# Filling pieces, a chunk's rounding and two waits moved inside a recurrence

**Profiler page.** The page is one execution under the profiler, slowest core; times in us unless marked ns, Lnnn a source line. Parts: engine busy times, 40 slices in busy tenths (PEclk is TensorE's granted clock), DMA queues, the critical chain, the costliest instruction groups (busy, mean ns, idle before and its releaser), DMA issues.

```text
span 1570.5 us, 21485 instructions
## 1 busy us (share of the span) xinstructions
PE 1533.7 (98%) x7704; PEld 1233.8 (79%) x7704; DVE 904.6 (58%) x1446; ACT 576.7 (37%) x885; POOL 209.8 (13%) x263
## 2 busy tenths in 40 slices
PE   8999999999999999999999999989999999999997
PEld 6876676788888888888788878767788888888885
DVE  6138667465666666333865742445566888887233
ACT  6134466444333333223326413236444232322221
POOL 2557212100000000000003451232100000000000
PEclk9999999999999999999999999999999999999998
DMA  6523112342232333232232341352332222333221
GB/s 214 216 75 101 61 42 88 108 147 94 94 107 86 101 95 113 92 110 73 83 104 101 110 136 41 101 194 88 134 133 95 94 93 93 98 103 119 93 92 72
DMA packets 58244, 164.72 MB, mean 105 GB/s; under 512 B 11952, under 2 KB 12344, under 8 KB 58048
## 3 DMA queue, kind: packets, MB, share of 16 engines
q1 hardware_dynamic: 52928, 158.07, 30.2%
q10 hardware_dynamic: 5248, 5.74, 1.2%
HBM read 148.83 MB, written 14.96 MB: 104 GB/s over the span
## 4 chain that ended last, share of the span: by engine, by line
PE 89%; DVE 4%; ACT 3%; DMA 2%; issue 1%; POOL 0%; SPq 0%; ACTq 0%; DVEq 0%; POOLq 0%
PE banks L1715 26%; PE banks L1717 26%; PE banks L1716 26%; PE banks L1814 2%; PE banks L1825 2%; PE banks L1854 2%; ACT w_hi L797 1%; PE banks L2132 0%; PE banks L2111 0%; DMA X<-in_x 0%; PE banks L2096 0%; PE banks L2123 0%; PE banks L2053 0%; DMA w_raw<-in_w_mix 0%; POOL w_lo L569 0%
## 5 line engine op out<-in xcount | busy, mean ns | idle before, releaser
L1715 PE MATMUL banks<-h_hi,w_hi 128*128 128x512 f32 x1312 | 526.3, 401 | 8.8 <-POOL w_lo L569 4.5
L1717 PE MATMUL banks<-h_hi,w_lo 128*128 128x512 f32 x1312 | 512.0, 390 | 0.0
L1716 PE MATMUL banks<-h_lo,w_hi 128*128 128x512 f32 x1312 | 511.8, 390 | 0.0
L797 ACT ACTIVATE w_hi<-w_raw 128x1024 fp32r<-128x1024 f32 (+1 forms) x226 | 249.3, 1103 | 468.2 <-PE banks L1717 417.3
L1715 PEld LDWEIGHTS banks<-h_hi,w_hi 128*128 128x128 f32 x1312 | 246.6, 188 | 89.6 <-issue 23.7
L1717 PEld LDWEIGHTS banks<-h_hi,w_lo 128*128 128x128 f32 x1312 | 246.5, 188 | 52.6
L1716 PEld LDWEIGHTS banks<-h_lo,w_hi 128*128 128x128 f32 x1312 | 246.8, 188 | 51.2 <-issue 3.1
L561 DVE TENSOR_TENSOR w_lo<-w_raw,w_hi 128x1024 fp32r<-128x1024 f32 (+1 forms) x168 | 217.9, 1297 | 83.9 <-ACT w_hi L797 83.6
L569 POOL TENSOR_TENSOR w_lo<-w_raw,w_hi 128x256 fp32r<-128x256 f32 x232 | 180.6, 810 | 363.0 <-ACT w_hi L797 362.9
L1715 PE MATMUL banks<-act_hi,w_hi 128*128 128x512 f32 x352 | 136.9, 389 | 0.0
L1716 PE MATMUL banks<-act_lo,w_hi 128*128 128x512 f32 x352 | 136.9, 389 | 0.0
(11 more groups left out here) (299 smaller groups left out, 1745.0 us busy)
## 6 DMA issues: line engine op xcount, KB each, us to landing
w_raw<-in_w_up SPq DMA_DIRECT2D x88, 512.0 KB, 3.4
w_raw<-in_w_fill SPq DMA_DIRECT2D x44, 512.0 KB, 3.5
w_raw<-in_w_down SPq DMA_DIRECT2D x32, 704.0 KB, 4.0
late_scratch<-stage SPq DMA_DIRECT2D x44, 256.0 KB, 2.0
w_raw<-in_w_mix SPq DMA_DIRECT2D x16, 512.0 KB, 4.5
sg<-late_scratch SPq DMA_DIRECT2D x16, 512.0 KB, 3.9
w_raw<-in_w_out SPq DMA_DIRECT2D x16, 512.0 KB, 3.5
w_raw<-in_w_in SPq DMA_DIRECT2D x13, 512.0 KB, 3.5
```

The source lines that it names most:

```text
L797: act.activation(w_hi[:, c.slot, 0:kt * P], w_raw[:, c.slot, 0:kt * P], ACT.Copy)\
L1715: pe.matmul(dst, w_h, hi[:, kr, :], start=first and n == 0, stop=False)
L1716: pe.matmul(dst, w_h, lo[:, kr, :], start=False, stop=False)
L1717: mm = pe.matmul(dst, w_l, hi[:, kr, :], start=False, stop=last and n == len(ks) - 1)
```

**Timings so far.**

| | before |
|---|---|
| time, median of 3 runs | 1572.69 us (1570.63 to 1573.17) |
| profiled execution: span | 1570.5 us |
| TensorE (PE) busy | 1533.7 us, 98% |
| VectorE (DVE) busy | 904.6 us, 58% |
| ScalarE (ACT) busy | 576.7 us, 37% |
| GpSimd (POOL) busy | 209.8 us, 13% |
| chain that ended last | PE 89%, DVE 4%, ACT 3%, DMA 2% |
| stretch of the inverses' transfers, 915 to 930 us | PE idle 2.77 us at one place |
| first level's products start | 929.54 us |

**Reference program.**

```python
def gated_delta_rule(q, k, v, g, beta):          # 4 heads, dk = dv = 128, chunks of 64 positions
    ...
    a_mat = beta[..., :, None] * jnp.einsum('nbhid,nbhjd->nbhij', k, k) * dec_strict
    eye = jnp.eye(CHUNK, dtype=jnp.float32)
    rhs = jnp.concatenate([(beta * gam)[..., None] * k, beta[..., None] * v], axis=-1)
    sol = lax.linalg.triangular_solve(a_mat + eye, rhs, left_side=True, lower=True)
    ...
    def step(s, xs):
        w_i, uv_i, p_i, qg_i, kd_i, gl_i = xs
        u = uv_i - jnp.einsum('bhid,bhde->bhie', w_i, s)
        o = jnp.einsum('bhid,bhde->bhie', qg_i, s) + jnp.einsum('bhij,bhje->bhie', p_i, u)
        s = gl_i[..., None, None] * s + jnp.einsum('bhid,bhie->bhde', kd_i, u)
        return s, o
...
        oa = gated_delta_rule(qa, ka, va, g, beta)
        oa = (rmsnorm(oa, gdn_norm_w[l]) * jax.nn.silu(za)).astype(x.dtype).reshape(b_, t_, VAL_A)
        ob = chunk_band_attention(qb, kb, vb, rel_bias[l])
        mix = jax.nn.sigmoid(ga) * (oa @ w_branch_a[l]) + jax.nn.sigmoid(gb) * (ob @ w_branch_b[l])
        x = x + mix @ w_out[l]
```

**Patch.** The plan of filling gains one piece before the levels (`placed`), one piece before the solve (`solve`), and two fewer in the attention (`unit`). SyncE stores the inverses behind the load of chunk 13 of the filling, as before, and issues its eight fetches of them only behind the load of chunk 14. ScalarE serves the third step of `inv` ahead of its own eight fetches instead of behind them. TensorE's wait on the solve's copies is gone (the recurrence's first product still waits on `r_u`, which VectorE gives behind the same copies); its wait on the copies of v moves from ahead of the attention to ahead of the first use of v; and the filling of output step 2 stands between the second and the third head's transposes.

```diff
--- before.py
+++ after.py
@@ -75,8 +75,9 @@
 
 
 FILL2, FILLED2 = fill_plan([("start", 1, 3, 1), ("norm", 8, 2, 1), ("gates", 2, 3, 1), ("rows", 4, 2, 1), ("keys", 4, 2, 1), ("inv", 3, 4, 1),
-                            ("level", 8, 1, 1), ("chunk", 8, 3, 2), ("out", 4, 3, 1), ("turn", 4, 2, 1),
-                            ("unit", 15, 19, 15)])
+                            ("placed", 1, 1, 1), ("level", 8, 1, 1), ("solve", 1, 1, 1),
+                            ("chunk", 8, 3, 2), ("out", 4, 3, 1), ("turn", 4, 2, 1),
+                            ("unit", 15, 17, 15)])
 FILL1, FILLED1 = fill_plan([("start", 1, 3, 1), ("norm", 6, 2, 1), ("turn", 3, 2, 1), ("compress", 5, 1, 1), ("scores", 2, 4, 1),
                             ("unit", 27, 30, 27)])
 assert FILLED1 == PIECES * 2 * DK
@@ -606,11 +607,14 @@
                     sp.dma_start(a16[n * GH * NT:(n + 1) * GH * NT, :, :],
                                  a_dram[at_, :, at_].rearrange("j n i -> n j i")).then_inc(a16_in, 16)
 
-            def place_inverses():
+            def store_inverses():
 
                 sp.wait_ge(sub_step, SUBSTITUTED)
                 sp.dma_start(inv_dram.rearrange("b n t j i -> (b n) (t j i)"),
                              inv16.rearrange("p t j i -> p (t j i)")).then_inc(inv_stored, 16)
+
+            def place_inverses():
+
                 sp.wait_ge(inv_stored, 16)
                 sp.wait_ge(inv_zero, 2)
                 place(sp, x_inv, 0)
@@ -700,7 +704,7 @@
                             sp.wait_ge(consts_in, 16)
                             sp.dma_start(consts[:, EARLY:], t_in["consts"][:, EARLY:]).then_inc(consts_in, 16)
                 elif name == "fill2":
-                    late(name, 1, late2, stage2, {10: fetch_blocks, 13: place_inverses})
+                    late(name, 1, late2, stage2, {10: fetch_blocks, 13: store_inverses, 14: place_inverses})
                 elif name == "mix2":
                     merge(name, 1, lambda: sp.wait_ge(turned[1], 4), "fill2", late2, stage2, 6, sg2)
                 else:
@@ -771,11 +775,13 @@
                 serve("inv", n)
                 mask(n)
             mask(3)
+            serve("placed", 0)
             for k in range(2 * GH):
                 if k < GH:
                     pool.wait_ge(i_bx, k + 1)
                     mask(GH + k)
                 serve("level", k)
+            serve("solve", 0)
             for c in range(NCH):
                 serve("chunk", c)
             for n in range(4):
@@ -1088,18 +1094,19 @@
                 serve("rows", h)
             for h in range(GH):
                 serve("keys", h)
-            for n in range(2):
+            for n in range(3):
                 serve("inv", n)
             act.wait_ge(inv_stored, 16)
             act.wait_ge(inv_zero, 2)
             place(act, y_inv, 1)
-            serve("inv", 2)
+            serve("placed", 0)
 
             for k in range(2 * GH):
                 act.wait_ge(i_bx, k + 1)
                 wait(act, i_pe, corrected(k - 2) if k >= 2 else 0)
                 act.activation(bx[:, k % 2, :, :], bank(BT + k % 2, NT), ACT.Copy).then_inc(i_cp, 1)
                 serve("level", k)
+            serve("solve", 0)
             for h in range(GH):
                 act.wait_ge(r_w, 2 * h + 1)
                 act.activation(w_t[:, h, :, :], bank(BT + h % 2, NT), ACT.Copy).then_inc(r_cp, 1)
@@ -1813,7 +1822,7 @@
             def turn(dst, src, n=P, last=None):
                 return pe.transpose(dst, src, ident[0:n, 0:n])
 
-            def attention(a, q_tile, k_tile, v_tile, first_values, fill):
+            def attention(a, q_tile, k_tile, v_tile, first_values, fill, values_in=None):
                 n = len(a.pairs)
                 for s in range(n + 3):
                     if s < n:
@@ -1840,6 +1849,8 @@
                     if 0 <= u < n:
                         j, _, b = a.pairs[u]
                         pe.wait_ge(a.fetched, 2 * u + 2)
+                        if values_in and u == 0:
+                            pe.wait_ge(*values_in)
                         if u % a.per_tile == 0:
                             wait(pe, a.low, j - 1)
                             if first_values:
@@ -2068,6 +2079,7 @@
 
             for n in range(3):
                 fill("inv", n)
+            fill("placed", 0)
             pe.wait_ge(d_dve, 11 * GH)
             pe.wait_ge(inv_in, 16 * 2 * NB)
 
@@ -2100,6 +2112,7 @@
                 if k:
                     corrections(k - 1)
             corrections(2 * GH - 1)
+            fill("solve", 0)
             pe.wait_ge(i_y, 2 * GH)
             pe.wait_ge(i_x, GH)
             for h in range(GH):
@@ -2110,7 +2123,6 @@
                             (y_inv[:, h, p, :], v_b[:, h, p, :])
                         mm = pe.matmul(banks[:, dst + h % 2, p * P:(p + 1) * P], lhs, rhs, start=True, stop=True)
                     mm.then_inc(r_w, 1)
-            pe.wait_ge(r_cp, 2 * GH)
 
             for c in range(NCH):
                 p, half, slot = c // 2, c % 2, c // 2 % 2
@@ -2145,7 +2157,8 @@
                 for p in range(NT):
                     mm = turn(banks[:, BT + h % 2, p * P:(p + 1) * P], o_nat[:, p, h, :])
                 mm.then_inc(f_pe, 1)
-            fill("out", 2)
+                if h == 1:
+                    fill("out", 2)
             fill("out", 3)
             for v in range(4):
                 fill("turn", v)
@@ -2154,11 +2167,11 @@
                 for k in range(NT):
                     mm = turn(banks[:, BO + v % 2, k * P:(k + 1) * P], p2b[:, 8 + v, k * P:(k + 1) * P])
                 mm.then_inc(turned[1], 1)
-            pe.wait_ge(v_copied[1], 4)
             pe.wait_ge(qkv_in["q"], 16)
             pe.wait_ge(qkv_in["k"], 16)
             attention(att2, lambda j: p2b[:, j, :], lambda j, b: p2b[:, 4 + j, :],
-                      lambda j, b, half, k: v2_nat[:, k, j * P + half * DH:j * P + (half + 1) * DH], None, fill)
+                      lambda j, b, half, k: v2_nat[:, k, j * P + half * DH:j * P + (half + 1) * DH], None, fill,
+                      (v_copied[1], 4))
             pe.wait_ge(oa_l, 4)
             merge("mix2", 1, (oa_hi, oa_lo), (ob_hi, ob_lo), att2.low, INFO["fill2"][0])
             residual("out2", 3, mix2_hi, mix2_lo, mix_hl[1])
```

**Effect.** Faster: a run takes 0.54% less time than it did.

| | before | after |
|---|---|---|
| median of 4 runs each | 1572.64 us (1570.63 to 1573.17) | 1562.88 us (1560.77 to 1564.33) |
| profiled execution: span | 1570.5 us | 1560.0 us |
| PE busy | 1533.7 us | 1530.2 us |

The ratio is 0.9946, with a 95% interval of 0.9934 to 0.9958: the change takes 6.6 to 10.4 us off, and the two medians stand 9.8 us apart. PE busy falls by 3.5 us at equal work: a matmul at the slow clock counts as longer busy time, and so do groups that wait between their matmuls.

What follows compares the result with a forecast made beforehand. TensorE, busy for 98% of the span, was taken as the bound. Gains of 2.5 us at the transfers and 4.7 us at other waits sum to 7.2, less 1.7: 5.5 us faster, 1567.2 us, 8 in 10 between 1564.5 and 1570.8.

Steps and rivals of the forecast that it cites:

- Inverses' transfers: Second block's recurrence: rounding the weight chunk before ScalarE's eight transfers wins about 2.5 of 4.1 us lost to gap and slow clock.
- the inverses' landing: Inverses back from DRAM, landing about 926.7 us before, were put 1 to 2 us later because they share the DMA engines.
- The wait on `y_inv`: After the last correction, the new filling piece covers TensorE's 1.1 us wait on y_inv.
- the wait on the solve's copies: The chunk's filling piece, no longer behind the wait on a_t's copies, covers 0.7 us.
- The output heads: Filling pieces between the second and third output head cover the 2.2 us of waits on oa.
- took back 1.7 us: Later head transposes delay oa's last low half, then bias table load and chunk rounding: TensorE waits a microsecond or two.
- The wait on v's copies: Attention: the moved wait on v_nat saves 0.7 us.
- The step that failed: Two of 112 filling pieces, 1.4 us each, move from attention into recurrence; matmul work stays the same.
- the feared wait: Output stage: TensorE, now ahead, waits a microsecond or two while ScalarE loads the bias table and rounds a chunk.
- the give-back that the prediction feared: The 1.7 us subtracted from the 7.2 us sum for TensorE's wait behind the bias table's load and a chunk's rounding.

**Why the prediction was right in its direction and too small.**

The kernel was forecast at 1567.2 us, 5.5 us faster; it took 1562.88, 9.8 us less by the medians and 8.5 by the ratio (0.9946 of 1571). The main cause is that TensorE, which is busy for 98% of the span, stands still for less time and no longer runs at half clock in the second block's recurrence, output and attention. Its waits between 850 and 1200 us sum to 6.3 us in place of 12.7, the granted clock over the changed stretch is 1.00 (it was 0.66 over the 5 us around the longest gap), and from the first decay row to the merge its trace has 227.0 us in place of 236.6, with the same matmuls. No part carries it alone. With the filling plan alone the kernel gained 2.8 us, with the transfers' order alone nothing that could be timed. Taken out of the whole change, the two pieces' shift behind the recurrence cost 5.3 us, the transfers' order 4.1 us and the place of the output step's pieces 2.2 us by the ratios, the last not clear of noise in the timed runs (its trace shows waits of 2.1 us back). That is 11.6 us, more than the 8.5 us of the whole, though the intervals are too wide for this sum to prove anything. The traces show more plainly that the parts lean on one another: from the last product of the recurrence to the first transpose of v the kernel before took 25.8 us, the filling plan alone 27.6, the whole change with only the later pieces put back 29.2, and the whole change 24.9.

- Inverses' transfers, with a weight chunk now rounded ahead of them: forecast, 2.5 us of a loss of 4.1 (a gap of 2.77 us and 1.3 us of slow clock), with TensorE then waiting for the inverses. The mechanism was right and the size a little low: TensorE still waits 1.12 us there, the clock stays at 1.00, so 3.0 us are won. The term that was mis-sized is the inverses' landing: put 1 to 2 us later, it came some 0.8 us later against the decay rows. Each fetch did take 1.7 to 1.8 us longer to land (medians of 3.7 and 3.9 us, from 2.0 and 2.1) beside the earlier weight load, but the fetches were issued 0.9 us earlier, because the store ahead of them landed in 3.2 us, not 4.6. With the transfers' order alone it was the other way round, 4.9 us for the store and 2.3 and 2.4 for the fetches, and the levels' first product came at the same 54.1 us behind the decay rows. From the decay rows to that product 3.7 us were gained in all, the added piece counted. The other 0.6 goes with a wait of 0.61 us on a weight chunk ahead of the changed code. Six of the eight traces have one there, of 0.61 to 0.84 us and under either order of the transfers; the trace of the whole change has none, so it isn't shown that the change removed it.
- The wait on `y_inv`, covered by the new piece ahead of the solve, and the wait on the solve's copies, taken out: forecast 1.1 and 0.7 us, measured 1.4 and 1.1. Right, and a little low.
- The output heads, whose transposes waited on `oa`, with filling pieces now between the second and third: the 2.2 us of waits on `oa` went, and with them 0.7 us on the normalised output, which the forecast did not count. The prediction then took back 1.7 us, for a chunk that ScalarE rounds behind the bias table's load. In the changed kernel that wait is 0.8 us, hardly more than the 0.7 of before, but an unforeseen wait took its place: 1.97 us until VectorE, busy with the normalising, copies a filled chunk out. From the last product of the recurrence to the first transpose of v 0.9 us were gained where 2.2 less 1.7 was forecast. The net came near by luck, on another road.
- The wait on v's copies, moved to the first use of v: forecast 0.7 us. The scores do start 0.7 us earlier, but that was luck as well, for it isn't kept: their next two groups take 0.7 us longer, since VectorE's first masking still waits for GpSimd's write to `rel`. With the filling plan alone and this wait in its old place, the kernel took the same 68.0 us from the first transpose of v to the merge. Without the shift of the later pieces the gain was kept (72.5 us for the 73.3 of before).
- The step that failed: the prediction treated the two filling pieces, moved from the attention to ahead of the levels and of the solve, as 2.7 us of work that moves, and booked nothing else for the attention. Moving them also shifts by half a chunk where every later chunk of the filling begins and ends, and with it the step at which ScalarE rounds the next one and VectorE copies the last one out. From the first scores to the merge the attention gained 1.8 us beyond the two pieces; counted from the first transpose of v, with the 0.7 us just named, it is 2.5, and the filling plan alone gains as much. In one step a copy no longer stands ahead of the masking of scores, which ends a wait of 0.74 us and a group of scores of 1.60 us in place of 1.13: 1.2 us. The rest lies in the first steps, where before waited 0.30 us on `at_p` and a group took 1.53 us for 0.93; what held these up is not traced further. With the later pieces put back on their old steps, and the rest of the change left, the attention was as long as before (62.4 us against 57.9, of which the pieces explain 2.7), and in the output stage the feared wait came in full, 3.78 us, with 14 matmuls at half clock behind it. So the give-back that the prediction feared was real: without the shift the wait alone is twice the 1.7 us that it said, and with the 2.8 us of slow clock nearly four times. The shift of pieces had taken it away.

Against the forecast's terms the traces have 1.2 us more at the transfers (0.6 of it not shown to be the change's), 0.7 at the two waits, 0.4 in the output stage and 1.8 in the attention: 4.1 of the 4.3 us by which the medians missed it. By the ratio it missed by 3.0 us.

What stays open is why the order of the transfers alone, with 1.6 to 2.0 us less in its trace, shows no gain in ten timed runs (ratio 1.000, 0.9991 to 1.0010). Its traced run was the fastest of the ten, and the second traced run of before was slower than all those it was compared with, so the traces may overstate the gain; that isn't tested.

**What to carry to other kernels.**

Where filling is cut into chunks that several engines serve in the same order, a piece put in at one step moves the chunk's ends in all later steps. Before moving one, list for each later step which chunk is rounded, which is copied out, and what that engine has to do first: putting the later pieces back on their old steps cost 5 us here, as much as any gap that the pieces fill. And undo parts from the whole as well as adding them to the old kernel: the transfers' order gained nothing that could be timed alone, and cost 4 us when it was taken out.

**What the runs showed of the hardware.**

Short gaps of TensorE differ in price. Behind gaps of 1.12, 1.76 and 1.97 us the granted clock stayed at 1.00.
